# The gated recurrence's level factors in natural order, one exponential for two, and the forget gate's affine moved to VectorE

**Profiler page.** One profiled execution on the slowest core, in us unless ns is written; L12 is line 12 of the kernel. 1 busy time (PEld: TensorE's weight loads), 2 busy tenths in 40 slices (PEclk: granted clock), 3 DMA queues, 4 the chain that ended last, 5 costly groups with the idle time before them and its releaser, 6 DMA issues.

```text
span 1359.3 us, 17507 instructions
## 1 busy us (share of the span) xinstructions
PE 1273.1 (94%) x6540; PEld 937.9 (69%) x6540; DVE 980.1 (72%) x926; ACT 714.1 (53%) x712; POOL 340.6 (25%) x193
## 2 busy tenths in 40 slices
PE   6989999999998998799999779999999999999994
PEld 2477888888978787749778256666666666666662
DVE  2767115554378888954435869999999999999982
ACT  2422325655365656434212257777777777777761
POOL 1022000111001010000001001555555556555322
PEclk9999999999999989899999879999999999999997
DMA  9521411113231133083063589999999999999991
GB/s 353 168 82 34 152 62 51 61 41 95 84 109 56 49 100 102 16 300 115 28 229 143 218 287 363 394 392 385 389 391 384 389 388 391 381 389 387 396 336 20
DMA packets 111839, 296.02 MB, mean 218 GB/s; under 512 B 7076, under 2 KB 33060, under 8 KB 111784
## 3 DMA queue, kind: packets, MB, share of 16 engines
q1 hardware_dynamic: 108264, 284.25, 56.0%
q0 software_dynamic: 3520, 11.01, 3.5%
HBM read 278.47 MB, written 16.78 MB: 217 GB/s over the span
## 4 chain that ended last, share of the span: by engine, by line
PE 80%; DVE 11%; ACT 3%; issue 2%; DMA 2%; POOL 1%; DVEq 0%; ACTq 0%; SPq 0%; POOLq 0%
PE ps L1641 22%; PE ps L1642 22%; PE ps L1643 21%; PE ps L1707 6%; DVE w_lo L1156 1%; DVE arena L1206 1%; PE ps L1768 1%; PE ps L1817 1%; PE ps L1690 1%; DVE arena L1240 1%; DVE arena L1415 1%; DVE arena L1416 1%; DMA arena<-in_w_mod_dram 1%; DVE arena L1248 1%; PE ps L1930 1%
## 5 line engine op out<-in xcount | busy, mean ns | idle before, releaser
L1641 PE MATMUL ps<-w_hi,act_hi 128*80 128x512 f32 (+1 forms) x856 | 342.1, 400 | 11.9 <-issue 6.2
L1568 DVE TENSOR_TENSOR w_lo<-arena,w_hi 128x2048 fp32r<-128x2048 f32 x144 | 325.4, 2286 | 25.7 <-ACT w_hi L1104 17.6
L1642 PE MATMUL ps<-w_lo,act_hi 128*80 128x512 f32 (+1 forms) x856 | 338.8, 396 | 0.0
L1643 PE MATMUL ps<-w_hi,act_lo 128*80 128x512 f32 (+1 forms) x856 | 337.6, 394 | 0.0
L1104 ACT ACTIVATE w_hi<-arena 128x2048 fp32r<-128x2048 f32 x135 | 258.6, 1918 | 94.0 <-PE ps L1643 94.0
L1641 PEld LDWEIGHTS ps<-w_hi,act_hi 128*80 128x80 f32 (+1 forms) x856 | 140.0, 164 | 71.9 <-issue 9.2
L1641 PE MATMUL ps<-act_hi,w_hi 128*128 128x320 f32 x576 | 185.4, 322 | 3.9 <-DVE w_lo L1156 3.2
L1643 PEld LDWEIGHTS ps<-w_hi,act_lo 128*80 128x80 f32 (+1 forms) x856 | 139.6, 163 | 59.9 <-issue 1.6
L1642 PE MATMUL ps<-act_lo,w_hi 128*128 128x320 f32 x576 | 180.7, 314 | 0.0
L1643 PE MATMUL ps<-act_hi,w_lo 128*128 128x320 f32 x576 | 180.7, 314 | 0.0
L1642 PEld LDWEIGHTS ps<-w_lo,act_hi 128*80 128x80 f32 (+1 forms) x856 | 140.1, 164 | 55.7 <-issue 1.2
(11 more groups left out here) (205 smaller groups left out, 1736.1 us busy)
## 6 DMA issues: line engine op xcount, KB each, us to landing
arena<-in_w_exp_gate_dram SPq DMA_DIRECT2D x64, 1024.0 KB, 8.4
arena<-in_w_exp_up_dram SPq DMA_DIRECT2D x64, 1024.0 KB, 7.4
arena<-in_w_exp_down_dram SPq DMA_DIRECT2D x64, 1024.0 KB, 7.4
arena<-in_w_mod_dram SPq DMA_DIRECT2D x24, 1024.0 KB, 5.4
arena<-in_w_in_dram SPq DMA_DIRECT2D x18, 1024.0 KB, 5.3
arena<-in_w_in_dram SPq DMA_DIRECT2D x12, 512.0 KB, 5.3
gl_raw<-arena SPq DMA_DIRECT2D x32, 160.0 KB, 1.8
arena<-gl_raw SPq DMA_DIRECT2D x8, 640.0 KB, 12.1
```

Of the source, the lines that this page charges most:

```text
L1568: v.tensor_tensor(EWl[sl], eraw[slot], EWh[sl].bitcast(F32), ALU.subtract).then_inc(s_el, 1)
L1641: t.matmul(out, sh, mh, start=start, stop=False)
L1642: t.matmul(out, sh, ml, start=False, stop=False)
L1643: return t.matmul(out, sl, mh, start=False, stop=stop)
```

**Starting point.**

- time, median of 3 runs: 1361.47 us (1361.14 to 1362.4)
- profiled execution, its time: 1361.14 us
- its span: 1359.3 us
- PE busy: 1273.1 us (94%)
- DVE busy: 980.1 us (72%)
- ACT busy: 714.1 us (53%)
- POOL busy: 340.6 us (25%)
- mean granted TensorE clock: 0.966
- chain that ended last: PE 80%, DVE 11%, ACT 3%, issue 2%, DMA 2%

**Computes.**

```python
def hgrn2_scan(q, f, i, s0):
    ...
    def step(S, inp):
        qc, lfc, kc, vc = inp
        b = jnp.cumsum(lfc, axis=2)
        inter = jnp.einsum('bhtd,bhde->bhte', qc * jnp.exp(b), S)
        rel = jnp.where(mask, b[:, :, :, None, :] - b[:, :, None, :, :], -jnp.inf)
        attn = jnp.einsum('bhtd,bhtsd,bhsd->bhts', qc, jnp.exp(rel), kc)
        o = inter + jnp.einsum('bhts,bhse->bhte', attn, vc)
        ...
    # called with log(f) as lfc and 1 - f as kc
def forget(z, lbd):
    f = lbd + (1.0 - lbd) * jax.nn.sigmoid(z.astype(jnp.float32))
```

**Modification.** For each level the subtraction is made in two instructions, one for the query halves and one for the key halves with its operands exchanged, each of 640 columns and written in the tokens' natural order. ScalarE then takes one exponential over all 1280 columns instead of two strided ones of 640. The query product reads and writes contiguous columns. The affine of the forget gate (`lb + oml * sigmoid`) goes from ScalarE to VectorE, in steps of its own ("fa"): after the gates of the first head, and after levels 4 and 6 of a head for the next one. At level 0 the diagonal product stands ahead of the level's two products instead of behind them. The semaphores follow.

```diff
--- before.py
+++ after.py
@@ -160,7 +160,8 @@
         bb = part(3200, 1280).rearrange("p (d t) -> p d t", d=2)
         E = [part(4480, 1280).rearrange("p (d t) -> p d t", d=2), part(5760, 1280).rearrange("p (d t) -> p d t", d=2)]
 
-        B_KB, B_BB, B_E = 1280, 3200, (4480, 5760)
+        B_KB, B_BB = 1280, 3200
+        EQ, EK = ([e[:, x, :] for e in E] for x in range(2))
         KC = [part(b, 640) for b in (7040, 11264)]
         QC = [part(b, 640) for b in (8320, 10624)]
         kTs = part(7040, 1280).rearrange("p (d t) -> p d t", d=2)
@@ -358,7 +359,7 @@
             return [("pf", h, 0, 0), ("pf", h, 0, 1), ("pf", h, 1, 0), ("pf", h, 1, 1), ("pq", h, 0), ("pq", h, 1)]
 
         STEPS += projections(0)[1:2] + [("f", 0, 0)] + projections(0)[2:4] + [("f", 0, 1)] + projections(0)[4:6]
-        STEPS.append(("kb", 0))
+        STEPS += [("fa", 0, 0), ("fa", 0, 1), ("kb", 0)]
         split("f", 1)
         STEPS += [("q", 0), ("qs", 0)]
         half(22, 2)
@@ -379,6 +380,8 @@
                     STEPS.append(todo.pop(0))
                 if h + 1 < H and lv in (3, 5):
                     STEPS.append(("f", h + 1, lv // 2 - 1))
+                if h + 1 < H and lv in (4, 6):
+                    STEPS.append(("fa", h + 1, lv // 2 - 2))
                 if lv == 0:
                     if h == 0:
                         STEPS.append(("modr", 6))
@@ -563,7 +566,6 @@
         s_rused = sem("s_rused")
         s_x = [sem(f"s_xin{i}") for i in range(4)]
         s_sq1, s_r1, s_xn, s_hf, s_hh, s_hl = (sem(n) for n in ("s_sq1", "s_r1", "s_xn", "s_hf", "s_hh", "s_hl"))
-        s_fa, s_lbr = sem("s_fa"), sem("s_lbr")
         s_cond, s_mrow, s_lbe, s_lame = sem("s_cond"), sem("s_mrow"), sem("s_lbe"), sem("s_lame")
         s_neg = sem("s_neg")
         s_pool = sem("s_pool")
@@ -666,13 +668,6 @@
 
         def width(key):
             return 1024 if key[0] == "q" else 2048
-
-        def crossed(base, lv, mine):
-            n, half = T * (2 << lv) // P, 64 >> lv
-            off = o_x + base + (half if mine else 0)
-            row = n - 1 if mine else n + 1
-            a = arena[:, off:off + 2 * row * half].rearrange("p (d m b) -> p d m b", d=2, b=half)
-            return a[:, :, 0:min(n, row):2, :]
 
         block = ctx.enter_context(nc.Block())
 
@@ -1000,10 +995,6 @@
                         act.wait_ge(s_scan, h)
                         filled(act, ("diag", h - 1))
                     evac(halves(Fb[:, d, :]), st, ACT.Sigmoid, src=as2(pair(1 - d)))
-                    act.wait_ge(free[1 - d], USE[st][2])
-                    if h == 0 and d == 0:
-                        act.wait_ge(s_lbr, 1)
-                    a.activation(Fb[:, d, :], Fb[:, d, :], ACT.Identity, scale=oml[:, d, h:h + 1], bias=lb[:, d, h:h + 1]).then_inc(s_fa, 1)
                 elif k == "q":
                     h = st[1]
                     act.wait_ge(s_f, h + 1)
@@ -1016,9 +1007,7 @@
                 elif k == "lev":
                     h, lv = st[1], st[2]
                     act.wait_ge(s_sub, LEVELS * h + lv + 1)
-                    for mine, scale in ((True, 1.0), (False, -1.0)):
-                        e = crossed(B_E[lv % 2], lv, mine)
-                        a.activation(e, e, ACT.Exp, scale=scale).then_inc(s_e, 1)
+                    a.activation(E[lv % 2], E[lv % 2], ACT.Exp).then_inc(s_e, 1)
                 elif k == "prep":
                     h = st[1]
 
@@ -1225,19 +1214,29 @@
                 v.tensor_scalar(onb, bank(6)[:, 0:P], rso, rz[n % 3][:, 0:1], ALU.mult, ALU.mult).then_inc(s_onb, 1)
                 own(s_onb)
 
+            def crossed(base, lv, mine):
+                n, half = T * lv_blocks(lv) // P, 64 >> lv
+                off = o_x + base + (half if mine else 0)
+                row = n - 1 if mine else n + 1
+                a = arena[:, off:off + 2 * row * half].rearrange("p (d m b) -> p d m b", d=2, b=half)
+                return a[:, :, 0:min(n, row):2, :]
+
+            def lv_blocks(lv):
+                return 2 << lv
+
             def middle(lv):
-                n, half = T * (2 << lv) // P, 64 >> lv
+                n, half = T * lv_blocks(lv) // P, 64 >> lv
                 off = o_x + B_BB + half - 1
                 a = arena[:, off:off + 2 * (T + 1)].rearrange("p (d m) -> p d m", d=2)[:, :, 0:T:2 * half]
-                return a.unsqueeze(3).broadcast_to([P, 2, n // 2, 2 * half])
+                return a.unsqueeze(3).broadcast_to([P, 2, n // 2, half])
 
             def natural(a, lv, mine):
                 v4 = a.rearrange("p (g x b) -> p x g b", x=2, b=64 >> lv)
                 return v4[:, ::-1] if mine else v4
 
             def sub(h, lv):
-                e, b = (a.rearrange("p d (m b) -> p d m b", b=128 >> lv) for a in (E[lv % 2], bb))
-                v.tensor_tensor(e, b, middle(lv), ALU.subtract).then_inc(s_sub, 1)
+                link(v.tensor_tensor(natural(EQ[lv % 2], lv, True), crossed(B_BB, lv, True), middle(lv), ALU.subtract))
+                v.tensor_tensor(natural(EK[lv % 2], lv, False), middle(lv), crossed(B_BB, lv, False), ALU.subtract).then_inc(s_sub, 1)
                 own(s_sub)
 
             def place(h, lv):
@@ -1375,19 +1374,21 @@
                         link(v.tensor_tensor(lbs, lbt[:, :, 0, :], lbt[:, :, 1, :], ALU.add))
                         link(v.reciprocal(lbs, lbs))
                         link(v.tensor_tensor(lb, lbt[:, :, 0, :], lbs, ALU.mult))
-                        v.tensor_scalar(oml, lb, -1.0, 1.0, ALU.mult, ALU.add).then_inc(s_lbr, 1)
-                        own(s_lbr)
+                        link(v.tensor_scalar(oml, lb, -1.0, 1.0, ALU.mult, ALU.add))
                     if 0 <= n_ < NI:
                         da_comb(n_)
                     if n_ >= 2:
                         da_norm(n_ - 2)
                     if 0 <= n_ < NI - 1:
                         da_max(n_ + 1)
+                elif k == "fa":
+                    h, d = st[1], st[2]
+                    dve.wait_ge(free[1 - d], USE[("f", h, d)][2])
+                    link(v.tensor_scalar(Fb[:, d, :], Fb[:, d, :], oml[:, d, h:h + 1], lb[:, d, h:h + 1], ALU.mult, ALU.add))
                 elif k == "kb":
                     h = st[1]
                     if h == 0:
                         dve.wait_ge(s_nv, 16)
-                    dve.wait_ge(s_fa, 2 * (h + 1))
                     v.tensor_scalar(Kb, Fb, -1.0, 1.0, ALU.mult, ALU.add).then_inc(s_f, 1)
                     own(s_f)
                 elif k == "q":
@@ -1407,17 +1408,17 @@
                     h, lv = st[1], st[2]
                     if lv + 1 < LEVELS:
                         sub(h, lv + 1)
-                    dve.wait_ge(s_e, 2 * (LEVELS * h + lv + 1))
+                    if lv == 0:
+                        diagonal(h)
+                    dve.wait_ge(s_e, LEVELS * h + lv + 1)
                     if lv >= 2:
                         filled(dve, ("lev", h, lv - 2))
                     elif lv == 1 and h:
                         filled(dve, ("o", h - 1))
-                    link(v.tensor_tensor(natural(QC[lv % 2], lv, True), natural(qh, lv, True), crossed(B_E[lv % 2], lv, True), ALU.mult))
-                    ins = v.tensor_tensor(natural(KC[lv % 2], lv, False), crossed(B_KB, lv, False), crossed(B_E[lv % 2], lv, False), ALU.mult)
+                    link(v.tensor_tensor(QC[lv % 2], qh, EQ[lv % 2], ALU.mult))
+                    ins = v.tensor_tensor(natural(KC[lv % 2], lv, False), crossed(B_KB, lv, False), natural(EK[lv % 2], lv, False), ALU.mult)
                     ins.then_inc(s_qk, 1)
                     own(s_qk)
-                    if lv == 0:
-                        diagonal(h)
                     if lv >= 2:
                         place(h, lv - 2)
                 elif k == "prep":
```

**Effect.** Run time went up by 0.81%.

The changed kernel took 1372.82 us (median of 4 runs, 1371.55 to 1374.29) against 1361.93 us for the kernel before on the same chip: 10.9 us more, ratio 1.0081, 95% interval 1.0063 to 1.0098. The forecast was 1363.5 us. The profiled execution took 1371.37 us.

What follows compares the result with a forecast made beforehand. TensorE was taken to bound most of the first head and half the next two, VectorE with ScalarE head ends and the last head; 2.5 - 1.0 + 2.0 - 1.8 + 1.5 - 1.2 = +2.0, so 1363.5 us, range 1358.8 to 1366.5.

Steps and rivals of the forecast that it cites:

- The pause in the first head: First head's first level: TensorE stands about 2.5 us while VectorE does the diagonal, then the two products; +2.5 us.
- The last two heads: Before the first product there, the diagonal fills VectorE's 0.88 us wait, giving back about 0.5 us each; -1.0 us.
- The split subtraction, less the exponential: Levels: ten of 28 split subtractions on the path, 0.2 us more each, +2.0; single exponentials save 0.15 some eight times, -1.2.
- The affine: Forget gate: leaves ScalarE's part of the path twice, -1.8 us; on VectorE 0.5 us each, three of six on path, +1.5.
- The rival that VectorE's added 9.4 us of work set the loss: Theory from the experiments, whole stage: VectorE's added work as such costs the time, not the diagonal's place; no chance given.
- The forecast's own other side: First head's pause is absorbed and shorter exponentials release VectorE at every head start: about 1358 us; no separate chance given.

**Why the prediction was wrong.**

The kernel was forecast 2 us slower and became 10.9 us slower. The main cause is the place of the diagonal product on VectorE. At level 0 it stands ahead of the two products that TensorE needs for the level. With that one thing changed in the kernel before, the median rose by 7.6 us (1362.24 to 1369.88; the ratio over all executions gives 6.5 us, interval 4.4 to 8.6); with it alone undone in the kernel after, the median fell by 8.3 us (1372.82 to 1364.53). The forecast had given it 1.5 us: 2.5 lost in the first head and 1.0 won in the last two. The step that failed is that gain in the last two heads, where TensorE's wait grew from 0.81 to 2.40 us instead. In the profiled executions the diagonal's place makes 4.6 to 4.7 us of TensorE's idle time in the recurrence's heads, of 7.9 us that the whole change adds there.

How it works: VectorE reads the diagonal from TensorE, and TensorE reads the products from VectorE. Each engine goes through its list in order, and TensorE makes the diagonal right before the level. With the diagonal first on VectorE, TensorE ends the diagonal and then stands while VectorE works 0.83 us on it and two times 0.83 us on products whose inputs were already there (in the first head since 377.1 us, while VectorE began the diagonal at 382.3). With the diagonal last, those products were done, or nearly, when TensorE came to them. Over the stage VectorE waited 13.4 us for the diagonal (3.3 before), and TensorE 8.7 us for the level's second product (2.8 before). The Trainium skill says, in "PSUM — Partial Sum Buffer", section "Engine vs sequencer instructions", that matmuls start and complete in program order; the trace agrees for the start: before, the first level's inputs were there at 379.0 us, and its matmuls still began only at 382.1, behind a modulation row and the diagonal.

Step by step:

1. **The pause in the first head, put at 2.5 us: right in its mechanism, and nearly in its size.** The trace shows 2.74 us, and it was not absorbed later. With the diagonal ahead in this head alone the heads' stretch was 3.0 us longer than with it behind in every head, TensorE's idle time in it 3.9 us more, and the median 3.8 us higher (1368.35 against 1364.53): somewhat more than the 2.5 us forecast. When only TensorE's order was changed, so that the diagonal came ahead of a 7 us row of matmuls, the pause was gone and the median fell from 1372.82 to 1366.65 us.

2. **The last two heads, where the diagonal was to fill a wait of VectorE and give back 1.0 us: this step failed, in its sign.** The forecast looked only at VectorE's idle 0.88 us before the products and took the diagonal as present. Before, in the third head (L1809 is the diagonal on TensorE, L1416 VectorE's second product, L1817 the level):

```profile
483.73 1.28 PE L1809 MATMUL ps<-arena 128*128 128x128 f32 x10
...
485.28 0.82 DVE L1416 TENSOR_TENSOR arena<-arena 128x640 f32<-128x640 f32 x1
...
486.15 1.38 PE L1817 MATMUL ps<-arena 128*128 128x128 f32 x10 [0.81 <-DVE arena L1416]
```

TensorE's diagonal begins at 483.73, only 0.7 us ahead of VectorE's first product at 484.42, and runs beside it. The same place after:

```profile
491.18 1.28 PE L1810 MATMUL ps<-arena 128*128 128x128 f32 x10
...
492.59 0.82 DVE L1253 TENSOR_TENSOR arena<-ps,arena 128x640 f32<-128x640 f32 x1 [1.23 <-PE ps L1810]
...
493.45 0.82 DVE L1418 TENSOR_TENSOR arena<-arena 128x640 f32<-128x640 f32 x1
...
494.31 0.82 DVE L1419 TENSOR_TENSOR arena<-arena 128x640 f32<-128x640 f32 x1
...
495.19 2.50 PE L1818 MATMUL ps<-arena 128*128 128x128 f32 x10 [2.40 <-DVE arena L1419]
```

VectorE waits 1.23 us for the diagonal, its products end 3.95 us after the start of the diagonal on TensorE, not 2.37, and TensorE's wait grows from 0.81 to 2.40 us. The fourth head shows the same 0.81 and 2.40. Part of this is made good again, since TensorE waited for VectorE right behind it before as well. What the later heads cost can be read from two pairs of kernels. From the diagonal ahead in the first head alone to ahead in all, the median rose by 4.5 us, the stretch by 2.7 and the idle time by 0.7. With the first head's pause removed by TensorE's order and the late ones kept, the median was 2.1 us above that with the diagonal behind in every head (1366.65 against 1364.53), while the idle time was 0.1 us more and the stretch 1.2 us shorter; that kernel also moved a row of matmuls. So both medians speak for a loss where a gain of 1.0 us was forecast; its size is open.

3. **The split subtraction, less the exponential, put at 2.0 - 1.2 = 0.8 us: measured 1.7 us alone.** The interval, 1.0001 to 1.0023, runs from 0.1 to 3.1 us, so 0.8 is not refuted. TensorE's wait for VectorE's placing of the levels grew from 9.5 to 11.2 us, and VectorE's waits for the exponential shrank from 10.4 to 8.1 us. What each of the two gave by itself was not measured.

4. **The affine, put at 1.5 - 1.8 = -0.3 us: measured +0.9 us alone, with an interval that has zero in it (-0.3 to +2.5 us).** It took 0.61 us on VectorE, not 0.5. The Trainium skill, in "VectorE: DVE Perf Modes", section "The perf-mode tier table", has fp32 tensor_scalar at twice the rate of fp32 tensor_tensor; the trace agrees for 1280 columns, which took 827 ns in the one and 1490 ns in the other, 1.8 times as long. Split and affine together, with the diagonal put back, cost 2.3 us.

5. **TensorE's clock, which the forecast left out.** From 381 to 391 us, before (the third figure from the end is the granted clock):

```profile
381.00:391.00 10.00, 9.55 (x72) 9.15 (x73) 7.28 (x8) 5.53 (x8) 0.00 (x0) 1.00 0.01 2
```

and after:

```profile
381.00:391.00 10.00, 7.26 (x43) 7.07 (x43) 5.78 (x7) 3.94 (x4) 0.00 (x0) 0.83 0.01 2
```

1.00 became 0.83, so a part of the stretch ran at 1.2 and not 2.4 GHz. From the first level to the second it took 5.82 us before and 7.24 after. But not every execution has that: with the diagonal ahead in the first head alone the pause was the same, 2.73 us, and the clock stayed whole:

```profile
381.00:391.00 10.00, 6.82 (x50) 6.38 (x51) 6.34 (x9) 3.97 (x4) 0.00 (x0) 1.00 0.01 2
```

There the same way took 5.69 us. So a lower clock added about 1.5 us at this place in one execution; in all its heads the busy time was 2.4 us more than before. Over the four profiled kernels with the diagonal ahead, nine level products stand behind a pause of 2.40 to 2.74 us: their ten matmuls took 2.50 us three times, 1.73 and 1.48 us once each, and 1.38 us, as behind short waits, four times. The kernel before has slow stretches too, 0.79 from 491 to 501 us. That the lower clock follows from the pause is not shown.

The rival that VectorE's added 9.4 us of work set the loss fell as the main cause: the diagonal's place adds no work and has the largest part of the loss. The rest, the 2.3 us, fits it, as TensorE's wait for the placing grew from 9.5 to 13.2 us there, but nothing separates the added work from the shorter exponentials. The forecast's own other side, that the pause would be absorbed because VectorE was waited for soon after anyway, is refuted by what the diagonal's place alone cost, 4.4 us at the lower end of its interval. Open stays the difference between the medians (7.6 and 8.3 us for the diagonal's place) and the heads' stretch in single profiled executions (4.9 and 5.7 us). The part of the program behind the heads, which no edit touches, took between 772.2 and 777.8 us in the eight profiled executions, and no run holds the clock fixed.

**What to carry to other kernels.**

When two engines feed each other in order, look at both lists: work moved into one engine's idle time is free only if its own input is there by then and nobody waits for what now stands behind it. Here the moved instruction needed something that the other engine made last, so filling VectorE's wait of 0.88 us, which looked free, lengthened the busiest engine's own wait from 0.81 to 2.4 us. On the engine that feeds the busiest one, put first what the busiest one waits for, and put last what it has only just made.

**What the runs showed of the hardware.**

- A VectorE tensor_scalar with two scalars read per partition took 611 ns on 128x640 and 546 ns on 128x512, fp32; with two constants it took 827 ns on 128x1280. The two sizes give 0.51 ns for a column, and so about 285 ns fixed; at the same rate the form with constants has about 175 ns fixed, and one with a single scalar read per partition, 753 ns on 128x1024, about 230 ns. By this estimate reading the two scalars per partition costs some 110 ns an instruction.
- The same pause of 2.7 us of TensorE had a lower granted clock behind it in one kernel's profiled execution (0.83 over 10 us) and not in two others (1.00). And the executions of one program differ in time along with their mean clock: with the affine alone moved, those at a mean of 0.968 took 1362.0 to 1363.9 us and the two at 0.965 took 1365.5 and 1366.0 us. The fastest, 1361.6 us, had 0.967.
